# Router products on transposed x1 with the norm's weights folded into the router's weights, and the shifts added by GpSimd

## What was changed

TensorE transposes x1 (in `xrow`) and not h2. VectorE multiplies the router's weights by the norm's gains times (1 + scale), once for context and once for latent tokens. The router's product now holds the 128 transposed tokens stationary and moves the 36 weight columns, so logits come out with tokens on partitions, all five tiles in one PSUM bank, and are not transposed back. VectorE multiplies all logits by the roots and adds rows with the bias and the shift's logits, which two small matmuls have spread over the partitions. The shift is added to h2 by GpSimd, and VectorE makes h2 in another order. Names of semaphores, tiles and places are left out of the diff.

```diff
@@ -254,8 +255,7 @@
         weights_ring = at("weights_ring", 2 * HL * UNIT, offset=base + RAW_MIX * UNIT * 4)
         rows_ring_base = pt_base - 10 * UNIT * 4
         rows_ring = at("rows_ring", 10 * UNIT, offset=rows_ring_base)
-        h2T_v = [h2T[:, :], pt[:, 0:D]]
-        rlT = orow[0:NR, 0:2 * P]
+        x1T_v = [x1T[:, :], pt[:, 0:D]]
         mtmp = osq[:, :]
         xrow = rows[:, :].rearrange("p (t n) -> p t n", t=NT)
         yr = yrow[:, :].rearrange("p (t n) -> p t n", t=NT)
...
@@ -314,6 +314,11 @@
         roc = kept("slot_onehot", 2 * NT * P, BF16)
         iota32 = at("iota32", NE)
         shl = at("shift_logits", 2)
+        assert 2 * KD * NR + NT * NR <= KD * 32 + 512
+        router_w = at("router_weights_with_gains", 2 * KD * NR, offset=cs_base)
+        bias_rows = at("router_bias_rows", NT * NR, offset=cs_base + 2 * KD * NR * 4)
+        rw_v = router_w[:, :].rearrange("p (s k n) -> p s k n", s=2, k=KD)
+        bias_v = bias_rows[:, :].rearrange("p (t n) -> p t n", t=NT)
         rr = at("window_norms", 16)
         ci_i = at("column_index", P, I32, offset=osq_base)
         tv_i = at("token_value", 2 + NT, I32, offset=osq_base + P * 4)
...
@@ -801,7 +806,7 @@
                 sp.wait_ge(h2_part, NT)
                 ring_load(12)
                 sp.wait_ge(h2_out, 16 * NT)
-                sp.wait_ge(h2t_done, 2 * NT)
+                sp.wait_ge(x1t_done, 2 * NT)
                 sp.wait_ge(x1sq, NT)
                 sp.wait_ge(rt_mm, 1 + NT)
                 for j in range(13, len(moe_loads)):
...
@@ -1008,20 +1013,26 @@
                 po.wait_ge(xsum, i + 1)
                 po.tensor_tensor(stat[:, 40 + i:41 + i], stat[:, 32 + i:33 + i], half[:, 0:1], ALU.pow).then_inc(x1rs, 1)

+            def shifted_h(i):
+                po.wait_ge(h2_part, i + 1)
+                po.tensor_tensor(yr[:, i, :], yr[:, i, :], br_v[:, 4 + min(i, 1), :], ALU.add).then_inc(h2_done, 1)
+
             merged_root(0)
             for i in range(1, NT):
                 merged_root(i)
                 x1_root(i - 1)
+            shifted_h(0)
             x1_root(NT - 1)
-            po.wait_ge(h2_done, NT)
+            for i in range(1, NT):
+                shifted_h(i)
+            po.wait_ge(tile_mm, 5 * NS)
             link(po.memset(xg[:, :], 0.0))
             link(po.memset(last_slot_w[:, :], 0.0))
             last_row, last_pair = po.to_reg(TOK - 1), po.to_reg(2 * TOK - 1)
-            po.wait_ge(h2_out, 16 * NT)
-            po.wait_ge(tile_mm, 5 * NS)
             po.wait_ge(rt_mm, 1 + NT)
             for x in range(2):
                 po.dma_start(g2[x], mod_d[6 + x].partition_broadcast(P)).then_inc(g2_in, 16)
+            po.wait_ge(h2_out, 16 * NT)

             def gather(p):
                 if p >= 1:
...
@@ -1332,41 +1343,30 @@
                     ac.wait_ge(x1sq, i)
                 ac.activation(pt[:, 1024:2048], xrow[:, i, :], ACT.Square, scale=1.0 / 32, accum_out=stat[:, 32 + i:33 + i]).then_inc(x1sq, 1)

-            def h2_columns(i):
+            def x1_columns(i):
                 for j in range(2 if i < NT - 1 else 1):
-                    ac.wait_ge(h2t_done, 2 * i + j + 1)
+                    ac.wait_ge(x1t_done, 2 * i + j + 1)
                     if i >= 2:
                         ac.wait_ge(rt_mm, 1 + i - 1)
-                    ac.activation(h2T_v[i % 2][:, j * 512:j * 512 + 512], bank(h2_bank(i, j)), ACT.Copy).then_inc(h2t_cp, 1)
+                    ac.activation(x1T_v[i % 2][:, j * 512:j * 512 + 512], bank(x1_bank(i, j)), ACT.Copy).then_inc(x1t_cp, 1)

             for i in range(NT):
                 merged_rows(0, i)
             split_hi(25)
             ac.wait_ge(rt_mm, 1)
-            link(ac.activation(shl[0:NR, :], bank(7)[0:NR, 0:2], ACT.Copy))
+            ac.activation(shl[0:NR, :], bank(7)[0:NR, 0:2], ACT.Copy).then_inc(shl_done, 1)
             for i in range(NT):
                 merged_rows(1, i)
                 if 0 < i < NT - 1:
                     x1_squares(i - 1)

-            def logit_rows(i):
-                ac.wait_ge(rt_mm, 1 + i + 1)
-                if i >= 2:
-                    ac.wait_ge(rl_done, i - 1)
-                ac.activation(rlT[:, i % 2 * P:(i % 2 + 1) * P], bank(2 + i % 2)[0:NR, 0:P], ACT.Identity, bias=shl[0:NR, min(i, 1):min(i, 1) + 1]).then_inc(rt_cp, 1)
-
-            h2_columns(0)
+            x1_columns(0)
             x1_squares(NT - 2)
-            h2_columns(1)
-            logit_rows(0)
-            h2_columns(2)
+            x1_columns(1)
             x1_squares(NT - 1)
-            logit_rows(1)
-            logit_rows(2)
-            h2_columns(3)
-            h2_columns(NT - 1)
-            logit_rows(3)
-            logit_rows(NT - 1)
+            x1_columns(2)
+            x1_columns(3)
+            x1_columns(NT - 1)
             ac.wait_ge(r_exp_in, 1)
             ac.activation(rex[:, :], rex[:, :], ACT.Exp).then_inc(r_exp, 1)
...
@@ -1759,47 +1759,40 @@
                         for k in range(KD):
                             ins = pe.matmul(bank(7)[0:NR, 0:2], wr_v[:, k, :], shift[:, 24 + k, :], start=(k == 0), stop=(k == KD - 1))
                         ins.then_inc(rt_mm, 1)
-
-            def transpose_h2(i):
-                pe.wait_ge(h2_part, i + 1)
+                    if n == 1 and u == 0:
+                        pe.wait_ge(shl_done, 1)
+                        for x in range(2):
+                            ins = pe.matmul(bank(7)[:, 256 + x * NR:256 + (x + 1) * NR], shl[0:NR, x:x + 1].broadcast_to([NR, P]), ident[0:NR, 0:NR], start=True, stop=True)
+                        ins.then_inc(shl_done, 1)
+
+            def transpose_x1(i):
+                pe.wait_ge(x1_done, i + 1)
                 for j in range(2):
                     if i >= 2:
-                        pe.wait_ge(h2t_cp, 2 * (i - 2) + j + 1)
+                        pe.wait_ge(x1t_cp, 2 * (i - 2) + j + 1)
                     elif i == 1:
                         pe.wait_ge(y_cp, 5 + j + 1)
                     for x in range(4):
                         k = 4 * j + x
-                        ins = pe.transpose(bank(h2_bank(i, j))[:, x * P:(x + 1) * P], yr[:, i, k * P:(k + 1) * P], ident[:, :])
-                    ins.then_inc(h2t_done, 1)
+                        ins = pe.transpose(bank(x1_bank(i, j))[:, x * P:(x + 1) * P], xrow[:, i, k * P:(k + 1) * P], ident[:, :])
+                    ins.then_inc(x1t_done, 1)

             def router(i):
-                pe.wait_ge(h2t_cp, min(2 * i + 2, 2 * NT - 1))
+                pe.wait_ge(x1t_cp, min(2 * i + 2, 2 * NT - 1))
+                if i == 0:
+                    pe.wait_ge(router_made, 4)
                 if i == NT - 1:
-                    pe.wait_ge(h2t_v, 1)
-                pe.wait_ge(rt_cp, i - 1) if i >= 2 else pe.wait_ge(y_cp, 8 + i)
+                    pe.wait_ge(x1t_v, 1)
                 for k in range(KD):
-                    ins = pe.matmul(bank(2 + i % 2)[0:NR, 0:P], wr_v[:, k, :], h2T_v[i % 2][:, k * P:(k + 1) * P], start=(k == 0), stop=(k == KD - 1))
+                    ins = pe.matmul(bank(7)[:, i * NR:(i + 1) * NR], x1T_v[i % 2][:, k * P:(k + 1) * P], rw_v[:, min(i, 1), k, :], start=(k == 0), stop=(k == KD - 1))
                 ins.then_inc(rt_mm, 1)

-            def logits(i):
-                pe.wait_ge(rt_cp, i + 1)
-                pe.transpose(bank(7)[:, i * NR:(i + 1) * NR], rlT[:, i % 2 * P:(i % 2 + 1) * P], ident[0:NR, 0:NR]).then_inc(rl_done, 1)
-
-            transpose_h2(0)
-            transpose_h2(1)
-            router(0)
-            transpose_h2(2)
-            router(1)
-            logits(0)
-            router(2)
-            logits(1)
-            transpose_h2(3)
-            logits(2)
-            transpose_h2(4)
-            router(3)
-            router(4)
-            logits(3)
-            logits(4)
+            transpose_x1(0)
+            transpose_x1(1)
+            for i in range(NT):
+                router(i)
+                if i + 2 < NT:
+                    transpose_x1(i + 2)

             pe.wait_ge(m_ready, 1)
             m3 = m16[:, :].rearrange("p (t e) -> p t e", t=NT)
...
@@ -2299,6 +2292,9 @@
             mix_low(NT - 1)
             split_lo(24)
             split_lo(25)
+            ve.wait_ge(mod_out, 16)
+            for s in range(2):
+                ve.tensor_tensor(rw_v[:, s], wr_v, mr[:, 1, :, s].unsqueeze(2).broadcast_to([P, KD, NR]), ALU.mult).then_inc(router_made, 1)
             ve.wait_ge(b_in, 16 * 6)

             def gated(n, i):
...
@@ -2328,10 +2324,10 @@
                 ve.wait_ge(x1rs, i + 1)
                 ve.scalar_tensor_tensor(yr[:, i, :], xrow[:, i, :], stat[:, 40 + i:41 + i], br_v[:, 2 + min(i, 1), :], ALU.mult, ALU.mult).then_inc(h2_part, 1)

-            def shifted_h(i):
-                ve.wait_ge(h2t_done, 2 * i + 2)
-                ve.tensor_tensor(yr[:, i, :], yr[:, i, :], br_v[:, 4 + min(i, 1), :], ALU.add).then_inc(h2_done, 1)
-
+            ve.wait_ge(shl_done, 2)
```

(44 more changed lines are left out.)

## What the kernel has to compute

```python
def rms_norm(x, g):
    y = xf * lax.rsqrt(jnp.mean(jnp.square(xf), axis=-1, keepdims=True) + EPS)
    return (y * g.astype(jnp.float32)).astype(x.dtype)
...
def hierarchical_moe(h, p):
    ...
    lg = (t @ p['w_router_group'] + p['b_router_group']).astype(jnp.float32)
    g_sel = jnp.argmax(lg, axis=-1)
    ...
    le = (t @ p['w_router_expert'] + p['b_router_expert']).astype(jnp.float32)
    ...
    top_v, top_i = lax.top_k(le_sel, TOP_K)
    ...
    y = routed_experts(t, e_id, w_pair, p['w_e1'], p['w_e3'], p['w_e2'])
...
def channel_sublayer(x, sh, sc, gt, p):
    h = rms_norm(x, p['g_pre_ffn']) * (1 + sc) + sh
    return x + gt * rms_norm(hierarchical_moe(h, p), p['g_post_ffn'])
```

## The kernel as it stood

| what | value |
| --- | --- |
| time, median of 3 runs | 1110.23 us (1108.8 to 1111.46) |
| time of the profiled execution | 1109.77 us |
| its span | 1108.0 us |
| TensorE matmul, busy | 993.3 us (90%) |
| VectorE, busy | 356.0 us (32%) |
| ScalarE, busy | 284.6 us (26%) |
| GpSimd, busy | 145.8 us (13%) |
| granted TensorE clock, mean | 0.96 |

### Profiler output for the unedited kernel

One profiled execution on the slowest core, in us unless ns is written; L12 is line 12 of the kernel. 1 busy time (PEld: TensorE's weight loads), 2 busy tenths in 40 slices (PEclk: granted clock), 3 DMA queues, 4 the chain that ended last, 5 costly groups with the idle time before them and its releaser, 6 DMA issues. The chain is left out here.

```text
span 1108.0 us, 14004 instructions
## 1 busy us (share of the span) xinstructions
PE 993.3 (90%) x5551; PEld 593.1 (54%) x5551; DVE 356.0 (32%) x640; ACT 284.6 (26%) x539; POOL 145.8 (13%) x234
## 2 busy tenths in 40 slices
PE   4899999999988889999995999997799998767976
PEld 2677778777766767888873333332233333222322
DVE  3554034121358888554185010000000000000007
ACT  4233214312357766212360100000000100000014
POOL 2123213000011220200031010000000110000002
PEclk9999999999969999999995999998899999888998
DMA  9733525444560022643376999999999999999994
GB/s 355 268 114 129 153 97 193 171 159 162 197 220 1 1 96 77 239 129 127 148 306 218 418 416 421 420 421 420 420 422 420 420 421 420 421 421 420 422 420 182
DMA packets 73334, 301.60 MB, mean 272 GB/s; under 512 B 8044, under 2 KB 14317, under 8 KB 48050
## 3 DMA queue, kind: packets, MB, share of 16 engines
q1 hardware_dynamic: 62064, 271.07, 61.8%
q0 software_dynamic: 11040, 29.54, 7.7%
q10 hardware_dynamic: 162, 0.05, 0.0%
HBM read 283.34 MB, written 25.33 MB: 279 GB/s over the span
## 5 line engine op out<-in xcount | busy, mean ns | idle before, releaser
L1459 PE MATMUL psum<-w_hi,act_hi 128*128 128x512 f32 (+1 forms) x480 | 187.4, 390 | 1.5 <-ACT rows L1235 1.4
L1461 PE MATMUL psum<-w_hi,act_lo 128*128 128x512 f32 (+1 forms) x480 | 183.0, 381 | 0.0
L1460 PE MATMUL psum<-w_lo,act_hi 128*128 128x512 f32 (+1 forms) x480 | 182.7, 381 | 0.0
L1869 PE MATMUL psum<-rows_ring,expert_x_columns 128*64 128x512 f32 (+1 forms) x488 | 119.0, 638 | 11.2 <-DMA rows_ring<-in_w_e 10.5
L1869 PE MATMUL psum<-weights_ring,expert_x_columns 128*64 128x512 f32 (+1 forms) x456 | 124.3, 616 | 5.2 <-DMA rows_ring<-in_w_e 4.8
L1390 ACT ACTIVATE expert_y<-psum 128x512 f32<-128x512 f32 x18 | 10.8, 598 | 420.1 <-PE psum L1880 420.1
L1459 PEld LDWEIGHTS psum<-w_hi,act_hi 128*128 128x128 f32 x480 | 90.2, 188 | 30.8 <-issue 14.2
L1461 PEld LDWEIGHTS psum<-w_hi,act_lo 128*128 128x128 f32 x480 | 90.2, 188 | 17.8
L2003 DVE TENSOR_TENSOR w_lo<-raw_mix,w_hi 128x2048 fp32r<-128x2048 f32 (+1 forms) x24 | 52.8, 2202 | 145.5 <-ACT w_hi L1130 145.5
L1460 PEld LDWEIGHTS psum<-w_lo,act_hi 128*128 128x128 f32 x480 | 90.4, 188 | 16.1
L1869 PE MATMUL psum<-raw_mix,expert_x_columns 128*64 128x512 f32 (+1 forms) x272 | 75.6, 618 | 3.8 <-DMA raw_mix<-in_w_e 1.3
(11 more groups left out here) (363 smaller groups left out, 1368.5 us busy)
## 6 DMA issues: line engine op xcount, KB each, us to landing
rows_ring<-in_w_e SPq DMA_DIRECT2D x71, 1024.0 KB, 27.5
weights_ring<-in_w_e SPq DMA_DIRECT2D x63, 1024.0 KB, 27.2
raw_mix<-in_w_e SPq DMA_DIRECT2D x36, 1024.0 KB, 26.8
raw_mix<-in_w_in SPq DMA_DIRECT2D x16, 1024.0 KB, 5.6
raw_mix<-in_w_ada SPq DMA_DIRECT2D x16, 1024.0 KB, 6.8
expert_slot_of_its_own<-in_w_e SPq DMA_DIRECT2D x11, 1024.0 KB, 28.7
pt<-in_w_e SPq DMA_DIRECT2D x11, 1024.0 KB, 27.0
ada_first<-in_w_ada SPq DMA_DIRECT2D x8, 1024.0 KB, 14.4
```

The lines of the kernel that those rows point to most:

```text
L1459: pe.matmul(out, a_hi(ka_), w_hi[:, kw, :], start=s, stop=False)
L1460: pe.matmul(out, a_hi(ka_), w_lo[:, kw, :], start=False, stop=False)
L1461: ins = pe.matmul(out, a_lo(ka_), w_hi[:, kw, :], start=False, stop=e)
L1869: ins = pe.matmul(out[x * w:(x + 1) * w, :], expert_xT[:, a:a + w], ring(slots[x % len(slots)])[:, kk * 512:(kk + 1) * 512], start=(k == 0 ...
```

## Expected

Full DMA engines after the loads' restart were taken as the limit, and before it the finished logits behind TensorE's queue. 0.5 + 1.0 - 0.35 - 0.4 gave about 0.8 us earlier: 1109.2 us, range 1106.2 to 1111.2.

## Timing with the edit

The kernel now needs 0.58% more time.

The changed kernel takes 1116.62 us (median of four runs, 1115.82 to 1117.36) against 1109.96 us for the kernel before on the same chip (median of four). The ratio is 1.0058, with a 95% interval of 1.0046 to 1.0070: it became 6.7 us slower, and the range that was given ended at 1111.2 us. The profiled execution took 1117.36 us; its span is 1115.6 us, against 1108.0 before.

A forecast was written before the change was run, and what follows sets the result against it.

The forecast's parts named there:

- the end moves with the restart of the experts' loads: Experts' stage: DMA engines are full at 420 GB/s from the loads' restart, so the end moves by as much as it.
- the x1 of the last tile comes 1 to 1.5 us earlier: VectorE ahead of the router: with its detour over h2 taken off, the last tile's x1 comes 1 to 1.5 us earlier.
- the first product starts where it did: TensorE in the router: the first product still waits for ScalarE's copies after the last merged rows, so its start stays.
- a product with 36 moving columns takes about 1.75 us: Router products on TensorE: sixteen instructions take about 1.75 us, 0.2 us less than before, five times, counted as 1.0 us.
- TensorE's queue stays as long as before: TensorE between first router product and last small transpose: nearly always busy, with a queue as long as before the change.
- only the last one had been counted: End of the router: the last logits' transpose and the wait for its copy go, 0.25 and 0.27 us, counted as 0.5.
- GpSimd's additions hide: Four late additions of 2.34 us each end near 583 us, stores some 3 us later, ahead of the loads' restart.
- The prediction's way to a loss: GpSimd and VectorE slow each other, additions double, the last store delays gather and first expert pass: about 1113 us; slower 0.15.
- one operation is added on the logits: VectorE after the router products: one more operation on the logits, costing 0.35 us.
- The small matmuls, counted at 0.4 us: TensorE ahead of the router products: added small matmuls, costing about 0.4 us.

## Looking back

### Why the prediction was wrong

The main cause: TensorE lost half its clock in the router, because the products were turned to hold the 128 tokens and move 36 columns. From 575 to 585 us it was granted 0.50 of its full clock instead of 0.87 (1.00 until the products were done), and the logits came 6.1 us later than in the kernel before. With the products of the changed kernel widened to 128 moving columns and nothing else altered, which is more work, the clock stayed at 1.00 and the logits came 8.2 us earlier than in the changed kernel. Why moving few columns costs the clock is not shown.

- That the end moves with the restart of the experts' loads: right. The restart came 6.47 us later, the time rose by 6.7 us.
- That the x1 of the last tile comes 1 to 1.5 us earlier and the first product starts where it did: right. The operation that makes it starts at 567.90 instead of 569.10 us, the first product at 566.78 instead of 567.23 us.
- That a product with 36 moving columns takes about 1.75 us, 0.2 less than before, so that five of them gain 1.0 us: this step failed. It was read from a row of eight matmuls with two moving columns, 0.95 us, which doubled gives 1.90; that row stood among dense products at full clock. The first product, still at full clock, took 1.98 us against 1.94 before, so no gain; the four others took 3.47 to 3.61 us at a granted clock of 0.50. The transposes between the products took 1.65 us, as the clock fell, and then 1.95; in the widened kernel a product took 1.95 us and a group of transposes 1.04. Four products at 1.52 us more or above and three groups of transposes at 0.6 to 0.9 more make about 8.5 us, near the 8.2 that the widened kernel gave back. The row said nothing of the clock that a run of such instructions is granted.
- That TensorE's queue stays as long as before: this fell with it. From the second product on TensorE had no gap up to the logits, so every slower instruction went into the time. At full clock the queue would have been shorter than forecast: with widened products, at 1.95 us no quicker than before, the logits came at 578.80 us, 2.1 us ahead of the kernel before, mostly because all the transposes of logits are gone and only the last one had been counted.
- That GpSimd's additions hide: this failed too. The prediction's way to a loss was that GpSimd and VectorE slow each other and the last store of h2 comes too late for the gathers. The additions did end well ahead of the gathers (585.79 us against 600.05). But while GpSimd adds, VectorE's operations with two SBUF operands wait. In the kernel before with this part alone the loads restarted 3.4 us later and the time rose by 2.8 us; in the changed kernel with widened products 5.7 us went into three small operations. In the changed kernel itself this was hidden, because the slow products let the additions end (585.79 us) before the logits came (586.98 us); with the additions put back on VectorE and the narrow products kept, the logits came no earlier, at 587.31 us.
- That one operation is added on the logits, 0.35 us: right, it took 0.34 us and 0.36 with the gap behind it. The small matmuls, counted at 0.4 us, did not delay the first product.

The two costs do not add up, as each hides behind the other: against the kernel before, the change cost 6.7 us, with wide products (GpSimd's cost alone) 4.7, with VectorE's additions (the clock's alone) 6.5 at the median of ten runs that spread from 1110.01 to 1119.78 us, with both taken away 1.0, which its interval does not part from zero.

The Trainium skill's page "TensorE: Matmul & The Clock Gate", section "What's actually happening", has the clock gate follow how busy TensorE has been. Taken as the busy time of the profile, the trace does not bear it out: TensorE was busy 10.00 of 10.00 us and stayed at 0.50. The measurement decides.

### What to carry to other kernels

Choosing which operand of a matmul is held and which moves can also be a choice about the clock: after turning a product, read the granted clock of that stretch, not only the durations, and try a widened copy of the product to tell the two apart. Before work is handed to GpSimd, look whether VectorE has operations on two SBUF operands at that time: here these waited. And where one cost is removed without the expected gain, look for a second that it hid, and test the two in all four combinations.

### What the runs showed of the hardware that was not expected

- A TensorE without a gap can run at half clock: 10.00 us busy of 10.00, at 0.50. With 36 columns moving, the kernel's granted clock fell from 1.00 to 0.50 near 569 us, after dense products, sixteen transposes, a gap of 0.64 us and one router product; with 128 columns moving in the same places, and the same gap, it stayed at 1.00. In the kernel before, that gap was 1.00 us and the clock stayed, so the gap alone does not explain the fall.
- In these runs VectorE and GpSimd excluded each other in operations on two SBUF operands. With the shift on GpSimd and the products widened, a subtraction of 128x20 elements took 1.99 us instead of 0.18, while the operation that reads PSUM and the reductions kept their time. It holds the other way as well: with the shift on VectorE, GpSimd's root of 128x1 elements took 6.06 us while VectorE ran four additions back to back, instead of 1.46 us behind one addition before the change and 0.54 us undisturbed. The Trainium skill's page "SBUF — State Buffer", section "SBUF: two separate sides", says that the two share a pair of ports, taken for a whole instruction by whichever starts first; the trace agrees, with the waits of about 2 us that end when an addition of 2.3 to 2.4 us does.
